# Moving the normalisation of the convolution's output by a block, and the samples' transposes by one unit

## The chip, the cores and the metric

One Trainium2 chip; the same program runs on 8 of its cores, each with one of 8 prompt sequences and 16 of 128 samples. There is no traffic between cores. The metric is the device time of the slowest core in microseconds; the median of three runs is taken. A core has engines that run their own instruction lists in order and wait for each other through semaphores: TensorE (PE in the profile, its weight loads PEld), VectorE (DVE), ScalarE (ACT), GpSimd (POOL) and SyncE (SP), which issues DMA transfers.

## What is computed

One layer of a decoder, for 8 x 2048 prompt positions and 128 sample positions, model width 1024, cut to what matters here:

```python
h = _rmsnorm(x, norm_g)
z = h @ w_in
a_val, a_gl, a_gate, b_u, b_v, b_gate = jnp.split(z, ...)      # 1024 columns each
a_in = a_val * jax.nn.sigmoid(a_gl)
a_conv = _depthwise_conv_valid(concatenate([conv_buf, a_in]), conv_w, conv_b)   # 31 taps
a_out = jax.nn.silu(_layernorm(a_conv, a_ln_g, a_ln_b)) * jax.nn.silu(a_gate)
vn = _layernorm(b_v, b_ln_g, b_ln_b)                            # per 128-position chunk, 8 heads
gated = einsum("hts,ncshd->ncthd", tril(w_s), vn) + b_s
b_out = b_u * gated * jax.nn.silu(b_gate)
y = x + jnp.concatenate([a_out, b_out], axis=-1) @ w_out
```

A final RMSNorm follows. Further outputs are the last rows of a_in and of b_v.

## The kernel before, in words

Each core holds its 2048 positions and 16 samples as xT, features on partitions. The program goes through stages, and TensorE's list is the backbone: the inputs are normalised and transposed (x_transposes(p), six parts, and x_transposes_sample for the 16 samples); gate(s, p) computes the SiLU gate of the convolution branch for four weight slots s and seven column parts p, where the last part also holds the samples; conv_in and conv make the convolution; v_tile makes b_v. Then come eight heads h with five column blocks b each, and at last the output projection, out_proj(n).

A head on TensorE is spatial(h,0), head_in(h,0), head_in(h,1), spatial(h,1), head_in(h,2), head_in(h,3), head_in(h,4); in head 0 each spatial stands behind block 0 or 2 instead. head_in of blocks 0 to 2 has 16 matmuls of 512 columns, of blocks 3 and 4 16 of 264. Each unit writes one of four PSUM buffers (pp), which `Pairs.take` (L36) hands out in turn: a unit waits until the reader of the unit four places earlier in TensorE's list is done. The reader of head_in(h,b) is VectorE's head_u(h,b); the reader of spatial(h,j) is VectorE's pair spatial(h,2j), spatial(h,2j+1), which writes tm.

For each block ScalarE runs head_gate(h,b) (SiLU of the gate half, L701, into sgb), VectorE then head_u (times u, L977, into ug), and head_mix (tm times ug, L1002, into mixB). Every engine runs in the order of its list, so an instruction that waits holds back all behind it.

Between the heads stands the rest of the convolution's LayerNorm. Its result lies in Y, 16 slices f of 128 x 1024. VectorE normalises f = 0 to 7 (conv_norm, L966), ScalarE f = 8 to 15 (conv_norm, L707). Both use lnb, which VectorE's conv_norm_shift (L961) writes once; ScalarE's norm of f = 8 waits for it. SP's sixteen DMA transposes (transpose_conv_out, L1393) start when all sixteen norms are done (`dve_nrm` 8 and `act_nrm` 8); the first two make chunk 0. ScalarE's ln_silu(i) (L718) takes the two halves of a chunk, and VectorE's mix_a (L1063) multiplies them into mixA; CHUNKS says behind which block each chunk stands, chunk 0 behind block (1,3), chunk 1 behind (2,2). ln_silu(0) waits for the two transposes of chunk 0 (`d_yt[0]` 32) and also for `dve_lt` 2: it overwrites a buffer that VectorE's sample_last_tap (L1028, L1031) reads. sample_norm_scale behind (2,1) uses the tap's result.

The order before: VectorE has the shift and norms 0, 1 behind head_mix(0,1), norms 2, 3 behind (0,2), 4, 5 behind (0,3), 6, 7 and the last tap behind (1,0). ScalarE has norms 8, 9 behind head_gate(0,1), 10, 11 behind (0,2), 12, 13 behind (0,3), 14, 15 behind (0,4).

The samples' transposes: x_transposes_sample on TensorE (L364) and the eight copies of x_out_sample on ScalarE (L633, `act_xt` 7), which gate(0,6) needs, stand behind gate(3,4); behind them come gate(0,5) and gate(0,6). Their input is VectorE's x_apply(16) (L843).

Of the kernel before, what the change touches and what calls it, by code (L numbers as in the profile page):

```python
# [74 lines left out]
def bf16_of(tile):  # L75

    return tile[:].bitcast(BF16)
# [7 lines left out]
def build_program():  # L85
# [30 lines left out]
    with es:  # L116
# [217 lines left out]
        def _(pe):  # L334
# [6 lines left out]
            def x_transposes(p):  # L341
                col, n, t0, nt = PARTS[p]
                if nt == 2:
                    bk = bf16_of(pairs.take(pe, ("xt", p, 0), act_xt, p + 1, dve_xt, p + 1))
                    halves = [bk[:, 0:1024], bk[:, 1024:2048]]
                else:
                    halves = [bf16_of(pairs.take(pe, ("xt", p, 0), act_xt, p + 1)),
                              bf16_of(pairs.take(pe, ("xt", p, 1), dve_xt, p + 1))]
                if p == 0:
                    pe.wait_ge(pool_c, 2)  # L350
                for i in range(nt):
                    t = t0 + i
                    pe.wait_ge(dve_xh, t + 1)
                    for k in range(8):
                        c = (k % 4) * n + i * 128
                        ins = pe.transpose(out=halves[k // 4][:, c:c + 128], in_=xh[:, t % 4, k * 128:(k + 1) * 128],  # L356
                                           identity=ident[:])
                    ins.then_inc(pe_xt, 1)

            def x_transposes_sample():  # L360
                bk = bf16_of(pairs.take(pe, "xts", act_xt, 7))
                pe.wait_ge(dve_xh, 17)
                for k in range(8):
                    ins = pe.transpose(out=bk[:, k * 16:k * 16 + NS], in_=xh[0:NS, 0, k * 128:(k + 1) * 128],  # L364
                                       identity=ident[0:NS, 0:NS])
                ins.then_inc(pe_xt, 1)

            def feature_major(bk, s, col, n):

                for j in range(2):  # L370
                    for k in range(8):
                        ins = pe.matmul(out=bk[:, j * 512:j * 512 + n], lhsT=ring[:, s, k, j * 128:(j + 1) * 128],  # L372
                                        rhs=xT[:, k, col:col + n], start=(k == 0), stop=(k == 7))
                return ins

            def gate(s, p):
                i = G_ORDER.index((s, p))
                bk = pairs.take(pe, ("g", s, p), act_sg, i + 1)
                if p == 0:
                    pe.wait_ge(dve_wc, s + 1)  # L380
                if s == 0:
                    pe.wait_ge(act_xt, p + 1)
                    if p < 6:
                        pe.wait_ge(dve_xt, p + 1)
                feature_major(bk, s, G_COLS[p][0], G_COLS[p][1]).then_inc(pe_g, 1)
# [185 lines left out]
            gate(1, 4)  # L571
            x_transposes(5)
            gate(2, 4)
            gate(3, 4)
            x_transposes_sample()
            for s in range(4):
                gate(s, 5)
                gate(s, 6)
# [30 lines left out]
        def _(act):  # L609
# [8 lines left out]
            def x_out(p):  # L618
                col, n, t0, nt = PARTS[p]
                act.wait_ge(pe_xt, t0 + nt)  # L620
                if p == 0:
                    act.wait_ge(d_vec, 16)
                bk = bf16_of(pairs.of["xt", p, 0])
                for k in range(4):
                    ins = act.activation(out=xT[:, k, col:col + n], in_=bk[:, k * n:(k + 1) * n], func=AF.Copy,
                                         scale=ng[:, k:k + 1])
                ins.then_inc(act_xt, 1)

            def x_out_sample():
                act.wait_ge(pe_xt, 17)  # L630
                bk = bf16_of(pairs.of["xts"])
                for k in range(8):
                    ins = act.activation(out=xT[:, k, SEQ:NTOK], in_=bk[:, k * 16:k * 16 + NS], func=AF.Copy,  # L633
                                         scale=ng[:, k:k + 1])
                ins.then_inc(act_xt, 1)

            def gate(s, p):
                col, n = G_COLS[p]
                act.wait_ge(pe_g, G_ORDER.index((s, p)) + 1)
                act.activation(out=mixA[:, 2 * s:2 * s + 2, col:col + n],  # L640
                               in_=pairs.of["g", s, p][:].rearrange("p (a b) -> p a b", a=2)[:, :, 0:n],
                               func=AF.Silu).then_inc(act_sg, 1)
# [50 lines left out]
            def head_gate(h, b):  # L693
                n = h * 5 + b
                cols = U_COLS[b][1]
                act.wait_ge(pe_b, n + 1)
                if n >= 2:
                    act.wait_ge(dve_ug, n - 1)
                else:
                    act.wait_ge(d_cvp, 16)  # L700
                act.activation(out=sgb[:, n % 2, 0:cols], in_=pairs.of["b", h, b][:, 0:cols],  # L701
                               func=AF.Silu).then_inc(act_gb, 1)

            def conv_norm(f):
                if f == 8:
                    act.wait_ge(dve_ln, 2)
                act.activation(out=Y[:, :, f, :], in_=Y[:, :, f, :], func=AF.Identity, scale=lr[:, f:f + 1],  # L707
                               bias=lnb[:, f:f + 1]).then_inc(act_nrm, 1)
# [13 lines left out]
            def ln_silu_sample():  # L722
                act.wait_ge(dve_slf, 2)
                act.activation(out=slS[:], in_=slf[:], func=AF.Silu).then_inc(act_lns, 1)
# [70 lines left out]
            gate(1, 4)  # L795
            x_out(5)
            gate(2, 4)
            gate(3, 4)
            x_out_sample()
            for s in range(4):  # L800
                gate(s, 5)
                gate(s, 6)
# [11 lines left out]
            for h in range(8):  # L814
                for b in range(4):
                    head_gate(h, b)
                    if h == 0 and b:
                        conv_norm(6 + 2 * b)
                        conv_norm(7 + 2 * b)
                    if (h, b) in CHUNKS:  # L820
                        ln_silu(2 * CHUNKS[h, b])
                        ln_silu(2 * CHUNKS[h, b] + 1)
                    if h == 6 and b == 0:
                        ln_silu_sample()
                head_gate(h, 4)
                if h == 0:
                    conv_norm(14)
                    conv_norm(15)
            for n in range(16):
                y_square(n)  # L830
            y_square_last()
# [5 lines left out]
        def _(dve):  # L837
# [127 lines left out]
            def conv_norm(f):  # L965
                dve.tensor_scalar(out=Y[:, :, f, :], in0=Y[:, :, f, :], scalar1=lr[:, f:f + 1], scalar2=lnb[:, f:f + 1],  # L966
                                  op0=ALU.mult, op1=ALU.add).then_inc(dve_nrm, 1)
# [230 lines left out]
            for h in range(8):  # L1198
                for b in range(4):
                    if h == 0:  # L1200
                        head_u(h, b)
                    if b % 2 == 0:
                        spatial(h, b)
                        spatial(h, b + 1)
                    if h:
                        head_u(h, b)
                    head_mix(h, b)
                    if h == 0 and b:
                        if b == 1:
                            conv_norm_shift()  # L1210
                        for f in range(2 * b - 2, 2 * b):
                            conv_norm(f)
                    if h == 1 and b == 0:
                        conv_norm(6)
                        conv_norm(7)
                        sample_last_tap()
                    if h == 2 and b == 1:
                        sample_norm_scale()
                    if h == 3 and b == 1:
                        sample_norm()  # L1220
                    if h == 5 and b == 1:
                        sample_affine()
                    if (h, b) in CHUNKS:
                        mix_a(CHUNKS[h, b])
                head_u(h, 4)
                head_mix(h, 4)
                if h == 6:
                    dve.wait_ge(act_lns, 1)
                    dve.tensor_tensor(out=mixA[:, :, SEQ:NTOK], in0=slS[:], in1=mixA[:, :, SEQ:NTOK],
                                      op=ALU.mult).then_inc(dve_mas, 1)  # L1230
# [345 lines left out]
```

## Time and profile before

| | us |
|---|---|
| median of three runs (517.47 to 517.88) | 517.85 |
| the profiled execution, slowest core | 515.83 |
| its span, core 2, first to last instruction | 514.3 |
| spans of cores 0, 1, 3 | 513.1, 512.4, 512.0 |
| spans of cores 4, 5, 6, 7 | 512.7, 513.9, 513.9, 512.5 |
| TensorE busy (97% of the span) | 499.5 |
| VectorE, ScalarE, GpSimd busy | 299.4, 177.0, 89.0 |

The profile shows one execution, and its own time is 2.0 us below the median of the runs. Times in its rows count from the start of the core's span. A row of the timeline gives the start, the length, the engine, the line of the kernel, the operation with the tiles that it writes and reads, the number of instructions merged into the row, and in brackets how long the engine stood idle before and what ended that. Where several instructions are merged, the length runs from the first start to the last end. The record of a matmul can be missing: a unit of 32 matmuls that is shown as x31 may have begun one matmul, 0.216 us, earlier than its row.

### The profile page before, as it was taken

To read this page: it belongs to the slowest core of one execution; us is meant where nothing else is said; L and a number is where in the kernel's file an instruction comes from. 1 tells how busy PE (TensorE), PEld (TensorE's weight loads), DVE (VectorE), ACT (ScalarE), POOL (GpSimd) and SP (SyncE) were. 2 spreads that over 40 slices of the span, in tenths; PEclk is the share of its full clock that TensorE was granted. 3 is DMA by queue.
4 is the path that set the end of the run, shared out by engine and by line. 5 is a ranking of instruction groups with operands and counts; after the bars stand their busy time and mean duration, and the time that the engine had idled before them with its cause. 6 is when DMAs were issued, how large, how long until landed. Compare 5 with 4: busy or idle time off the path is not lost.

```text
span 514.3 us, 9188 instructions; the slowest of 8 cores (512.0 to 514.3 us)
## 1 busy us (share of the span) xinstructions
PE 499.5 (97%) x3309; PEld 300.6 (58%) x3339; DVE 299.4 (58%) x629; ACT 177.0 (34%) x257; POOL 89.0 (17%) x122
## 2 busy tenths in 40 slices
PE   7999999999999999999999999999999999999994
PEld 3679577666767767655544566555555444444443
DVE  1545336224585699867589788766765343334534
ACT  2768642111111111144234754547451111111112
POOL 2113111017054071031123100021000000000000
PEclk9999999999999999999999999999999999999999
DMA  7997958807244172350010679988422643334532
GB/s 205 332 330 220 209 154 126 186 19 138 47 84 84 32 112 56 73 94 13 1 52 11 119 103 133 157 117 148 76 35 65 196 149 138 142 114 164 190 143 83
DMA packets 49808, 62.39 MB, mean 121 GB/s; under 512 B 36059, under 2 KB 36619, under 8 KB 49219
## 3 DMA queue, kind: packets, MB, share of 16 engines
q1 hardware_dynamic: 43843, 45.30, 32.7%
q0 software_dynamic: 5632, 16.25, 20.1%
q8 instruction: 27, 0.44, 0.4%
q10 hardware_dynamic: 288, 0.24, 0.1%
q14 instruction: 18, 0.15, 0.1%
HBM read 60.16 MB, written 11.13 MB: 139 GB/s over the span
## 4 chain that ended last, share of the span: by engine, by line
PE 90%; DMA 4%; issue 2%; DVE 1%; ACT 1%; SPq 1%; POOLq 0%; DVEq 0%; ACTq 0%
PE pp L372 29%; PE pp L417 22%; PE pp L527 20%; PE pp L457 11%; PE pp L431 4%; DMA s_wst<-w_in 4%; PE pp L481 1%; PE pp L356 1%; SPq L1369 1%; PE pp L539 1%; PE pp L410 0%; PE pp L510 0%; ACT s_xT L633 0%; ACT s_Y L707 0%; DVE s_ring L848 0%
## 5 line engine op out<-in xcount | busy, mean ns | idle before, releaser
L372 PE MATMUL pp<-s_xT,s_ring 128*128 128x512 bf16 (+2 forms) x1071 | 170.6, 317 | 4.1 <-DVE s_xT L858 1.0
L372 PEld LDWEIGHTS pp<-s_xT,s_ring 128*128 128x128 bf16 x1088 | 105.0, 98 | 63.3 <-issue 4.9
L417 PE MATMUL pp<-s_ring,s_xT 128*128 128x512 bf16 x384 | 85.0, 380 | 0.0
L417 PEld LDWEIGHTS pp<-s_ring,s_xT 128*128 128x128 bf16 x384 | 54.5, 145 | 25.9
L527 PE MATMUL pp<-s_WO,s_mixA 128*128 128x512 bf16 x232 | 56.0, 379 | 0.5 <-issue 0.2
L651 ACT ACTIVATE s_th<-pp 128x512 f32<-128x512 f32 x32 | 19.1, 598 | 108.2 <-PE pp L417 108.2
L527 PE MATMUL pp<-s_WO,s_mixB 128*128 128x512 bf16 x238 | 56.3, 380 | 0.1
L879 DVE SCALAR_TENSOR_TENSOR s_X<-s_th,pp 128x256 bf16<-128x256 f32 x64 | 24.0, 415 | 48.1 <-ACT s_th L651 48.1
L750 ACT ACTIVATE s_yjunk<-s_yb 128x1024 bf16<-128x1024 f32 (+1 forms) x16 | 16.9, 1057 | 89.6 <-DVE s_yb L1075 89.6
L893 DVE TENSOR_SCALAR s_T<-s_Wl,s_M 128x384 bf16<-128x384 bf16 x128 | 41.9, 400 | 0.0
L1269 POOL TENSOR_SCALAR s_rowsf<-s_X 32x2048 f32<-32x2048 bf16 x6 | 32.3, 5376 | 47.6 <-DVE s_aS L874 47.3
L527 PEld LDWEIGHTS pp<-s_WO,s_mixB 128*128 128x128 bf16 x240 | 23.5, 98 | 28.3
L527 PEld LDWEIGHTS pp<-s_WO,s_mixA 128*128 128x128 bf16 x240 | 23.4, 98 | 28.1 <-issue 0.2
L701 ACT ACTIVATE s_sgb<-pp 128x512 f32<-128x512 f32 (+1 forms) x40 | 20.0, 509 | 51.1 <-PE pp L372 47.2
L1075 DVE TENSOR_TENSOR s_yb<-pp,s_yb 128x1024 f32<-128x1024 f32 x15 | 18.3, 1223 | 30.9 <-PE pp L527 30.9
L690 ACT ACTIVATE s_vhat<-pp,s_smv 128x1024 bf16<-128x1024 f32 x16 | 19.1, 1203 | 37.9 <-POOL s_smv L1337 37.9
L457 PE MATMUL pp<-s_ring,s_xT 128*128 128x512 bf16 x128 | 30.3, 380 | 0.0
L457 PE MATMUL pp<-s_vW,s_xT 128*128 128x512 bf16 x128 | 30.2, 379 | 0.0
L1243 POOL TENSOR_TENSOR s_smy<-s_smy,s_mhalf 128x1 f32<-128x1 f32 (+1 forms) x17 | 9.3, 548 | 117.8 <-DVE s_smy L1121 113.1
L977 DVE TENSOR_TENSOR s_ug<-pp,s_sgb 128x512 f32<-128x512 f32 (+1 forms) x40 | 23.2, 581 | 9.8 <-ACT s_sgb L701 9.6
L417 PE MATMUL pp<-s_vW,s_xT 128*128 128x512 bf16 x128 | 27.8, 380 | 0.0
L925 DVE BATCH_NORM_STATS2 s_smv<-pp 128x6 f32<-128x512 f32 x32 | 20.6, 686 | 11.9 <-PE pp L457 11.9
(136 smaller groups left out, 511.1 us busy)
## 6 DMA issues: line engine op xcount, KB each, us to landing
s_xf<-x SPq DMA_DIRECT2D x16, 512.0 KB, 15.9
s_ring<-w_in POOLq DMA_DIRECT2D x16, 512.0 KB, 7.4
s_yb<-x SPq DMA_DIRECT2D x16, 512.0 KB, 4.4
y<-s_yb SPq DMA_DIRECT2D x15, 512.0 KB, 2.9
s_wst<-w_in SPq DMA_DIRECT2D x4, 1024.0 KB, 17.8
s_WO<-w_out POOLq DMA_DIRECT2D x8, 512.0 KB, 8.9
s_vW<-w_in POOLq DMA_DIRECT2D x4, 512.0 KB, 10.8
s_st<-st SPq DMA_DIRECT2D x4, 480.0 KB, 12.3
```

Of the source, the lines that this page charges most:

```text
L372: ins = pe.matmul(out=bk[:, j * 512:j * 512 + n], lhsT=ring[:, s, k, j * 128:(j + 1) * 128], rhs=xT[:, k, col:col + n], start=(k == 0), st ...
L417: ins = pe.matmul(out=bk[:, j * 512:(j + 1) * 512], lhsT=xT[:, k, 2 * u + j:SEQ:PH], rhs=w, start=(k == 0), stop=(k == 7))
L431: ins = pe.matmul(out=bk[:, g * 128:(g + 1) * 128].rearrange("p (c f) -> p c f", f=PH)[:, :, 0:n], lhsT=XT[:, c2 % 2, 8 * q + g, 16 - d:16 ...
L457: ins = pe.matmul(out=bk[0:P, half * 512:(half + 1) * 512], lhsT=xT[:, k, col:col + P], rhs=w, start=(k == 0), stop=(k == 7))
L527: ins = pe.matmul(out=bk[0:P, half * 512:(half + 1) * 512], lhsT=m[:, k % 8, col:col + P], rhs=WO[:, k, half * 512:(half + 1) * 512], star ...
L651: act.activation(out=th[:, n % 2, :, :], in_=bk[:].rearrange("p (a b) -> p a b", a=2)[:, :, 0:256], func=AF.Tanh, scale=0.5).then_inc(act_ ...
L701: act.activation(out=sgb[:, n % 2, 0:cols], in_=pairs.of["b", h, b][:, 0:cols], func=AF.Silu).then_inc(act_gb, 1)
L879: dve.scalar_tensor_tensor(out=X[:, c2 % 2, :, p * 8:(p + 1) * 8], in0=th[:, n % 2, j, :].rearrange("p (g c) -> p g c", c=8), scalar=1.0, ...
L893: ins = dve.tensor_scalar(out=T[:, i % 2, :, c, :], in0=Wl[:, c2 % 2, q * n:(q + 1) * n].rearrange("p (g l) -> p g l", l=LAGS), scalar1=M8 ...
L925: dve.bn_stats(out=vbn[0:P, t, 6 * half:6 * half + 6], in_=v[0:P, half * 512:(half + 1) * 512]).then_inc(dve_bn, 1)
L977: dve.tensor_tensor(out=ug[:, n % 2, 0:cols], in0=pairs.of["b", h, b][:, 512:512 + cols], in1=sgb[:, n % 2, 0:cols], op=ALU.mult).then_inc ...
L1269: pool.tensor_scalar(out=rowsf[96:128, :, :].rearrange("q p (g c) -> q g p c", c=8), in0=X[96:128, c2 % 2, 16 * j:16 * j + 16, :].rearrang ...
```

## The change

VectorE's conv_norm_shift and norms 0, 1 move behind head_mix(0,2), norms 2, 3 behind (0,3), 4, 5 behind (1,0), 6, 7 behind (1,1); the last tap moves behind (1,2). ScalarE's norms 8, 9 move behind head_gate(0,2), 10, 11 behind (0,3), 12, 13 behind (0,4), 14, 15 behind (1,0). The samples' transposes and their copies move ahead of gate(3,4). No instruction is added or removed.

```diff
@@ TensorE; the same two lines move in ScalarE's list (x_out_sample)
             gate(2, 4)
+            x_transposes_sample()
             gate(3, 4)
-            x_transposes_sample()
@@ ScalarE
                     head_gate(h, b)
-                    if h == 0 and b:
-                        conv_norm(6 + 2 * b)
-                        conv_norm(7 + 2 * b)
+                    if h == 0 and b >= 2:
+                        conv_norm(4 + 2 * b)
+                        conv_norm(5 + 2 * b)
+                    if h == 1 and b == 0:
+                        conv_norm(14)
+                        conv_norm(15)
...
                 head_gate(h, 4)
                 if h == 0:
-                    conv_norm(14)
-                    conv_norm(15)
+                    conv_norm(12)
+                    conv_norm(13)
@@ VectorE
                     head_mix(h, b)
-                    if h == 0 and b:
-                        if b == 1:
+                    if h == 0 and b >= 2:
+                        if b == 2:
                             conv_norm_shift()
-                        for f in range(2 * b - 2, 2 * b):
-                            conv_norm(f)
-                    if h == 1 and b == 0:
-                        conv_norm(6)
-                        conv_norm(7)
+                        conv_norm(2 * b - 4)
+                        conv_norm(2 * b - 3)
+                    if h == 1 and b < 2:
+                        conv_norm(4 + 2 * b)
+                        conv_norm(5 + 2 * b)
+                    if h == 1 and b == 2:
                         sample_last_tap()
```

## Rows read from the trace of the kernel before

**Rows 1.** Stages: stretch, its length, busy PE, PEld, DVE, ACT, POOL, clock, DMA.

```profile
320.00:504.00 184.00, 182.90 (x1034) 94.02 (x1051) 95.28 (x146) 57.49 (x73) 15.01 (x26) 1.00 0.51 130
```

**Rows 2.** List of waits, TensorE, core 2: us in total, times, longest.

```profile
PE pp L372 <- DVE s_tm L989: 0.9, 1, 0.9
```

**Rows 3.** Timeline around the samples' transposes, core 2.

```profile
61.00 6.85 PE L372 MATMUL pp<-s_xT,s_ring 128*128 128x512 bf16 x31
...
62.64 0.73 DVE L843 TENSOR_SCALAR s_xh<-s_xf,s_smx 16x1024 bf16<-16x1024 f32 x1
...
68.08 1.98 PE L372 MATMUL pp<-s_xT,s_ring 128*128 128x264 bf16 x16
...
68.87 1.42 ACT L633 ACTIVATE s_xT<-pp,s_vec 128x16 bf16<-128x16 bf16 x8
...
70.44 12.76 PE L372 MATMUL pp<-s_xT,s_ring 128*128 128x264 bf16 x112 [0.39 <-ACT s_xT L633]
```

**Rows 4.** Timeline of TensorE, heads 0 to 2, core 2 (L481 is spatial).

```profile
278.69 7.07 PE L372 MATMUL pp<-s_xT,s_ring 128*128 128x512 bf16 x31
...
289.65 0.61 PE L481 MATMUL pp<-s_wsT,s_vhat 128*128 128x128 bf16 x8
...
297.87 0.61 PE L481 MATMUL pp<-s_wsT,s_vhat 128*128 128x128 bf16 x8
...
305.37 0.61 PE L481 MATMUL pp<-s_wsT,s_vhat 128*128 128x128 bf16 x8
...
313.17 7.22 PE L372 MATMUL pp<-s_xT,s_ring 128*128 128x512 bf16 x47
```

**Rows 5.** Timeline of VectorE, same stretch, core 2.

```profile
284.80 0.69 DVE L1002 TENSOR_TENSOR s_mixB<-s_tm,s_ug 128x512 bf16<-128x512 f32 x1 [0.17 <-DVE s_ug L977]
...
288.69 0.69 DVE L977 TENSOR_TENSOR s_ug<-pp,s_sgb 128x512 f32<-128x512 f32 x1 [2.01 <-ACT s_sgb L701]
289.30 1.40 DVE L989 SCALAR_TENSOR_TENSOR s_tm<-pp,s_vec,s_Cm 128x512 f32<-128x512 f32 x2
290.62 0.68 DVE L1002 TENSOR_TENSOR s_mixB<-s_tm,s_ug 128x512 bf16<-128x512 f32 x1
291.22 1.00 DVE L966 TENSOR_SCALAR s_Y<-s_Y,s_sml 128x1024 bf16<-128x1024 bf16 x2
...
297.99 1.00 DVE L966 TENSOR_SCALAR s_Y<-s_Y,s_sml 128x1024 bf16<-128x1024 bf16 x2
298.90 1.20 DVE L1028 TENSOR_TENSOR s_w30B<-s_w30B,s_aS 16x1024 f32<-16x1024 f32 x1
...
301.42 0.67 DVE L977 TENSOR_TENSOR s_ug<-pp,s_sgb 128x512 f32<-128x512 f32 x1
```

**Rows 6.** Timeline of ScalarE, same stretch, core 2.

```profile
282.46 0.60 ACT L701 ACTIVATE s_sgb<-pp 128x512 f32<-128x512 f32 x1 [1.21 <-PE pp L372]
285.67 2.37 ACT L707 ACTIVATE s_Y<-s_Y,s_sml 128x1024 bf16<-128x1024 bf16 x2 [2.61 <-DVE s_sml L961]
287.95 0.57 ACT L701 ACTIVATE s_sgb<-pp 128x512 f32<-128x512 f32 x1
...
304.17 4.25 ACT L718 ACTIVATE s_sl<-s_yt,s_vec 128x1024 bf16<-128x1024 bf16 x2
308.31 0.38 ACT L701 ACTIVATE s_sgb<-pp 128x264 f32<-128x264 f32 x1
```

**Rows 7.** Timeline: first transposes of core 2; then three rows of core 6.

```profile
299.12 6.34 SPq L1393 DMA_TRANSPOSE s_yt<-s_Y  x4
...
298.68 6.42 SPq L1393 DMA_TRANSPOSE s_yt<-s_Y  x4
305.55 4.20 ACT L718 ACTIVATE s_sl<-s_yt,s_vec 128x1024 bf16<-128x1024 bf16 x2 [1.73 <-DMA s_yt<-s_Y]
313.02 7.21 PE L372 MATMUL pp<-s_xT,s_ring 128*128 128x512 bf16 x48
```

**Rows 8.** Stretch behind the last matmul: length, PE busy, granted clock, DMA.

```profile
507.60:511.90 4.30, 0.00 (x0) 1.00 0.42 168
```

More of the change, by code:

```diff
@@ L797, in _ @@
             gate(2, 4)
+            x_out_sample()
             gate(3, 4)
-            x_out_sample()
             for s in range(4):
```

## The prediction

> **What bounds the kernel now.** I read the stages first (busy time by stretch): from 320 to 504 us TensorE is busy 182.90 of 184.00 us [rows 1], and the list of waits names only two short ones for TensorE after the start-up, 0.9 us for VectorE's spatial result (s_tm) [rows 2] and 0.39 us for ScalarE's sample columns (s_xT, L633) [rows 3]. So TensorE sets the end, nothing after 320 us gives lost time back, and each edit is worth the change in TensorE's idle time, one for one. Then I read the two places of the waits in order of time, engine by engine, because an edit that moves VectorE and ScalarE work by a block matters only through what TensorE waits for next. All times are of core 2, the slowest, if no other is named.
>
> **Samples' transposes.** Now gate(0,5) is followed by a gap of 0.39 us, until ScalarE's eight sample copies (68.87, 1.42 us long) are done; the next matmul starts at 70.44 [rows 3]. After the change the transposes run when gate(2,4) ends, 61.00 + 16 x 0.216 = 64.45. Their input, x_apply(16), is done at 62.64 + 0.73 = 63.37 [rows 3], 1.08 us ahead, so no new wait there. ScalarE copies them out behind gate(2,4)'s SiLU, some 3 us before they are wanted, while TensorE is in gate(3,4). The transposes cost TensorE the same in either place. The PSUM buffer that they take is that of gate(1,4), long read, and gate(3,4) takes the buffer of x_transposes(5), whose copies are done before that too. The gap goes: 0.39 us as the profile counts it, 0.54 with the refilling of the pipeline (112 matmuls take 12.76 us [rows 3], so 128 from 68.08 would end 0.54 earlier). I take 0.45 off.
>
> **The stall at head_in(1,0) goes.** PSUM has four buffers, handed out in TensorE's order, so each unit waits for the reader of the unit four before. head_in(1,0) has spatial(0,1)'s buffer and waits for VectorE's second tm pair, which ends at 289.30 + 1.40 = 290.70 [rows 5]. It is late because ScalarE, behind the shift, spent 285.67 to 288.0 on two norms before gate (0,2) at 287.95 [rows 6], though TensorE had that gate's input ready at 285.6. TensorE's spatial(1,0) starts at 289.65 and lasts 0.45, spatial(1,1) starts at 297.87 [rows 4], two units of 16 x 0.216 = 3.455 later than head_in(1,0): that one began at 290.96 instead of 290.10, a loss of 0.86. After the change no norm stands ahead of gate (0,2). A gate starts 3.77 after its head_in (278.69 to 282.46) [rows 4, 6]; head_in(0,2) starts at 282.15, so its gate is at 285.92, done at 286.52, head_u at 286.68, tm from 287.29, done at 288.69. That is 1.4 us ahead of need: the 0.86 goes, for the moment.
>
> **What is late next.** The shift moves behind head_mix(0,2), to 286.68 + 0.61 + 1.32 = 288.61 for the mix [rows 5]. From a mix to ScalarE's first norm is 0.87 now (284.80 to 285.67) [rows 5, 6], so norm 8 starts at 289.48, having kept ScalarE's queue shut since 286.5, with gates (0,3), (0,4), (1,0), (1,1) behind it. Before gate (1,1) now stand four pairs of norms, 2.28 each (285.67 to 287.95), and three gates, 0.48, 0.28 and 0.28 (0.57 and 0.38 less an overlap of 0.1) [rows 6]: gate (1,1) starts at 289.48 + 4 x 2.28 + 1.04 = 299.64, not when its input is there, at about 297.3. TensorE stands these delays: head_u(0,3) is done at about 292.7, wanted at 293.55; the tm pair of head 1 at about 297.2, wanted at 297.45; the second at 304.2, wanted at 304.5. The last two are close, and cost at most 0.3, which the larger stall below swallows.
>
> VectorE: head_u(1,1) 299.64 + 0.60 + 0.17 = 300.41, mix 0.86 later, the last two norms 0.60 after that, 301.87, done 1.00 later at **302.87**; now they are done at 297.99 + 1.00 = 298.99 [rows 5]. All sixteen DMA transposes of the norms wait on SP's queue for this moment, so they start 3.9 us later. ScalarE's ln_silu(0), behind gate (1,3), waits for the first two transposes and also for the last tap, which this change moves behind head_mix(1,2): tm pair from 302.78 (0.09 overlap), 1.32, head_u 0.86, mix 0.61, tap from 305.57, lasting 2.52 + 0.08 [rows 5], done at 308.17. The transposes: now ln_silu starts 304.17 - 299.12 = 5.05 after the first issue [rows 6, 7] without waiting, so they need no more; 303.00 + 5.05 = 308.05. Both say that ln_silu starts at about **308.3**, 4.1 us later than now; the two waits have nearly equal ends, so repairing one alone would not help.
>
> Behind ln_silu(0) and (1) ScalarE has gate (1,4); behind the two mix_a halves VectorE has head_u(1,4), mix and the tm pair of spatial(2,0). TensorE's spatial(2,1) wants the former's buffer, head_in(2,2) the latter's. Core 6 shows the price already: there the transposes were late, ln_silu started at 305.55 after a wait of 1.73, and head_in(2,2) started at 313.02 [rows 7], 7.47 later, which is where the tm pair then let it start. So head_in(2,2) starts at 308.3 + 7.47 = 315.77. Without a stall it would be at 313.17 - 0.86 = 312.31 [rows 4]. The new stall is 3.46, in two parts (before spatial(2,1) and before head_in(2,2)), against 0.86 removed: **+2.6**.
>
> Afterwards the same order repeats: the samples' norm scale in block (2,1) and the second chunk in (2,2) follow with the same steps from the later base as now, and TensorE is later by as much. SP's later transposes have room: the two of chunk 1 are issued right behind the first two, and are wanted a head later. On POOL's queue, load_slot(22, 2) stands behind the power for the samples and starts some 3 us later, for a slot wanted at head 6; the w_out loads stand behind the last transposes and then behind ScalarE, for the output projection. I cost these at nothing; their cover is at least a head of 14.9 us (297.87 to 305.37 is half of one [rows 4]).
>
> **Sum.** -0.45 + 2.6 = +2.15 with transposes as quick as on core 2. On core 6 the pass came 305.55 - 298.68 = 6.87 after the first issue [rows 7]: that would make ln_silu start at 309.87 and the sum 1.57 more, +3.7. One more of the eight cores waits for its transposes now, the other six do not. The kernel's time is its slowest core's, and three cores lie within 0.4 us, so one late landing among them is about as likely as none; I add 0.5: **+2.65**. The profiled execution took 515.83 (span 514.3); the median of the runs is 517.85. The edits change idle time inside the span, so I add the sum to the median: **520.5**. Bounds: 520.0 - 0.7 (errors in a chain of some twenty steps, 0.3, and the samples' gap at 0.54 with no landing late) up to 521.6 + 0.6 (the w_in load for slot 1, which POOL issues when head_in(1,4) ends, would meet the first transposes).
>
> **TensorE's clock.** From 507.6 to 511.9 no matmul ran and the granted clock stayed at 1.00, the level of 2.4 GHz [rows 8]; the two parts of the new stall are under 2 us each, so I let the matmuls behind them run at full rate. The Trainium skill, "TensorE: Matmul & The Clock Gate", Part 1, says that the array's clock is halved by default and that only activity frees it, so idle stretches between bursts can bring the lower level back. By that rule the stall would cost more than itself; by the row it would not, and the row decides.
>
> **Rivals.**
> (a) Faster: ln_silu's delay stays covered. TensorE waits only if ln_silu starts after 312.31 - 7.47 = 304.84. Then the two removed stalls are the whole effect, -0.45 - 0.86 = -1.3, 516.5. It needs the last norm pair done by 299.8, and the tap too; for it speaks that now (304.17) core 2 has 0.7 of room there, against it that gate (1,1) alone moves beyond 299. 0.06.
> (b) No difference: ln_silu starts near 306.2, where the new stall equals what is removed, 517.9. That needs both transposes to land in one flight and the tap to be earlier by 2 us, for example if the norms on ScalarE overlap more than the 2.28 shown. 0.09.
> (c) The forecast, early or late landing: 0.83. It has 519.3 to 522.2 by itself.
> (d) The clock falls after the stall. A stretch at half rate loses half its length; taking the 4.3 us of the row as that stretch, 2.2 more, 522.7. 0.02.
> That the change does not do what it says is excluded: it only reorders instructions in three queues.
>
> **How the numbers follow.** 0.2% is 1.04 us, about what a measurement of this kernel can tell from no change. Faster 0.06 (a), same 0.09 (b), slower 0.85 (c and d). The range 518.8 to 522.2 takes (c) whole with the upper end of (b).
>
> **What would show it.** TensorE's wait for L633 gone; the wait for s_tm gone at head_in(1,0) but back at head_in(2,2), with one for s_ug (head_u(1,4)) before spatial(2,1), 3 to 5 us in all; ln_silu(0) idle some 4 to 6 us before its start, released by the tap or a transpose; first transposes at about 303 minus 0.45. Were TensorE free of waits between 300 and 316, the chain from gate (1,1) to the last norm would be wrong; were ln_silu to start at 308 with no stall behind it, the count of buffers would be.

## The result and the profile after

The changed kernel took 524.52 us (median), the kernel before 517.47 in the same comparison: ratio 1.0135, 95% interval 1.012 to 1.015, so it is slower, by some 7.0 us. The forecast was slower by 2.65, 520.5, with an upper end of 522.2; the time lies 2.3 us above that end. The direction held, and the size was too small by more than half.

The page of the changed kernel, its slowest core (the digits of PEclk are the granted clock in 40 slices):

```profile
span 523.0 us, 9218 instructions; the slowest of 8 cores (515.7 to 523.0 us)
...
PE 506.8 (97%) x3339; PEld 302.8 (58%) x3339; DVE 300.0 (57%) x629; ACT 177.6 (34%) x257; POOL 89.2 (17%) x122
...
PEclk9899999999999999999999998999999999999999
```

TensorE is still the engine that sets the end. The list of waits of that core, core 5 (engine, line, what it waited for: us in total, times, longest):

```profile
...
PE pp L372 <- DVE s_ring L851: 2.0, 1, 2.0
...
PE pp L481 <- DVE s_ug L980: 1.5, 1, 1.5
PE pp L372 <- DVE s_tm L992: 1.4, 1, 1.4
...
PE pp L372 <- DVE s_ug L980: 0.3, 1, 0.3
```

The wait for ScalarE's sample copies (L633, [rows 3]) is gone. The wait for s_tm [rows 2] is no longer at head_in(1,0); it is back at a later place, and a new one for s_ug stands ahead of it. (The 2.0 for s_ring lies in the start-up, ahead of anything that the change touches.) The timeline of TensorE on core 5, where [rows 4] had one gap, shows the place:

```profile
299.90 0.61 PE L481 MATMUL pp<-s_wsT,s_vhat 128*128 128x128 bf16 x8
300.34 7.22 PE L372 MATMUL pp<-s_xT,s_ring 128*128 128x512 bf16 x48
307.40 0.61 PE L481 MATMUL pp<-s_wsT,s_vhat 128*128 128x128 bf16 x8
307.86 3.61 PE L372 MATMUL pp<-s_xT,s_ring 128*128 128x512 bf16 x16
311.81 3.61 PE L372 MATMUL pp<-s_xT,s_ring 128*128 128x512 bf16 x16 [0.34 <-DVE s_ug L980]
316.89 0.61 PE L481 MATMUL pp<-s_wsT,s_vhat 128*128 128x128 bf16 x8 [1.47 <-DVE s_ug L980]
318.89 8.90 PE L372 MATMUL pp<-s_xT,s_ring 128*128 128x512 bf16 x48 [1.39 <-DVE s_tm L992]
```

From spatial(1,1) at 299.90 to spatial(2,0) at 307.40 nothing is lost; then there are short gaps ahead of head_in(2,1), spatial(2,1) and head_in(2,2). The last row says more than its gap: the 48 matmuls of head_in(2,2) to head_in(2,4) (16 of 512 columns and 32 of 264, merged) take 8.90 us, where the 48 of the same blocks of head 1, at 300.34, take 7.22. Busy time by stretch on this core (length, then busy PE, PEld, DVE, ACT, POOL, then granted clock, DMA share, GB/s):

```profile
318.80:323.20 4.40, 4.31 (x13) 1.67 (x14) 3.90 (x7) 0.00 (x0) 0.00 (x0) 0.61 1.02 191
319.80:323.20 3.40, 3.40 (x10) 1.20 (x9) 3.08 (x6) 0.00 (x0) 0.00 (x0) 0.50 1.03 190
323.20:334.80 11.60, 11.60 (x77) 7.01 (x76) 8.75 (x17) 8.24 (x8) 1.14 (x2) 1.00 1.03 166
```

Behind the stall the granted clock is 0.61 in the mean of 4.4 us, and 0.50, the level of 1.2 GHz, in the last 3.4 of them; then it is back at 1.00. [Rows 1] had 1.00 in the mean of all 184 us.

A second profile of the same kernel, beside the experiments (521.80 against 515.12 us for the kernel before on that chip, ratio 1.0124, interval 1.0105 to 1.0144), is easier to account for, since it lacks core 5's longer start-up. It was put down ahead with this:

> The changed kernel once more, as it stands, beside the runs of the others. In its first profile one die also showed stretches at a granted clock of 0.81 near 36, 330 and 351 us. If those belong to the change, they are here again. If they came from elsewhere, they are not, and what remains is the stall (11.4 to 14.5 us from spatial(2,0) to head_in(2,2) instead of 7.8) and a fall to 0.50 behind it on at least half of the cores: ratio to the kernel before 1.012 to 1.015, as for the norms' part alone, less 0.4 us for the samples' part.

Its slowest core, core 1, is one where a transpose came late. Its timeline (SPq is SP's queue, PE L527 the output projection):

```profile
300.50 1.00 DVE L969 TENSOR_SCALAR s_Y<-s_Y,s_sml 128x1024 bf16<-128x1024 bf16 x2
...
301.64 10.49 SPq L1397 DMA_TRANSPOSE s_yt<-s_Y  x4
...
303.21 0.61 PE L481 MATMUL pp<-s_wsT,s_vhat 128*128 128x128 bf16 x8
...
303.92 0.53 POOL L1250 DMA_DIRECT2D s_ring<-w_in  x1 [14.27 <-PE pp L372]
...
305.93 1.21 DVE L1034 TENSOR_TENSOR s_w30B<-s_w30B,s_tS 16x1024 f32<-16x1024 f32 x1 [0.17 <-DVE s_w30B L1031]
...
310.08 4.14 ACT L718 ACTIVATE s_sl<-s_yt,s_vec 128x1024 bf16<-128x1024 bf16 x2 [7.96 <-DMA s_yt<-s_Y]
...
315.50 1.01 PE L481 MATMUL pp<-s_wsT,s_vhat 128*128 128x128 bf16 x8 [4.26 <-DVE s_ug L980]
317.50 8.73 PE L372 MATMUL pp<-s_xT,s_ring 128*128 128x512 bf16 x46 [0.98 <-DVE s_tm L992]
...
400.95 1.24 PE L527 MATMUL pp<-s_WO,s_mixA 128*128 128x512 bf16 x5
```

The last tap (L1034) is done at 307.14, but ln_silu (L718) waits for a transpose until 310.08. For the end of the heads, the first row of the output projection on core 2 in the timeline of the kernel before:

```profile
394.88 1.46 PE L527 MATMUL pp<-s_WO,s_mixA 128*128 128x512 bf16 x6
```

From spatial(2,0) to head_in(2,2) core 1 now takes 317.50 - 303.21 = 14.29 us; before it was 313.17 - 305.37 = 7.80 [rows 4]: **6.49** of stall. From head_in(2,2) to the output projection it takes 400.95 - 317.50 = 83.45; before it was 394.88 - 313.17 = 81.71. This stretch holds the same matmuls and no wait of note, and TensorE's row by stretch has the clock at 0.50 from the stall up to 320.90 (length, busy PE, granted clock, DMA share, GB/s):

```profile
314.20:320.90 6.70, 4.41 (x17) 0.50 1.04 195
```

So the clock's fall costs **1.74**. The account is -0.45 (samples) - 0.86 (old stall) + 6.49 + 1.74 = +6.9; measured are +6.4 by the ratio (0.0124 x 515.12) and +6.7 by the medians.

### The profile page after: what moved, and what is told of

Same layout as the page of the kernel before. It is cut to its first block, busy times and chain, and to the rows that moved or that the text cites. A ratio compares the mean times of both kernels' runs of the same rounds, so it can differ in the third digit from the quotient of the medians.

```text
span 523.0 us, 9218 instructions; the slowest of 8 cores (515.7 to 523.0 us)
## 1 busy us (share of the span) xinstructions
PE 506.8 (97%) x3339; PEld 302.8 (58%) x3339; DVE 300.0 (57%) x629; ACT 177.6 (34%) x257; POOL 89.2 (17%) x122
## 4 chain that ended last, share of the span: by engine, by line
PE 92%; DMA 3%; issue 1%; DVE 1%; ACT 1%; SPq 1%; POOLq 0%; DVEq 0%; ACTq 0%
PE pp L372 32%; PE pp L417 21%; PE pp L527 20%; PE pp L457 11%; PE pp L431 4%; DMA s_wst<-w_in 3%; PE pp L481 1%; PE pp L356 1%; PE pp L539 1%; SPq L1373 0%; PE pp L410 0%; ACT s_sl L718 0%; PE pp L510 0%; DVE s_ring L851 0%; PE pp L444 0%
## 5 line engine op out<-in xcount | busy, mean ns | idle before, releaser
L372 PE MATMUL pp<-s_xT,s_ring 128*128 128x512 bf16 (+2 forms) x1088 | 177.9, 325 | 4.5 <-DVE s_ring L851 2.0
L372 PEld LDWEIGHTS pp<-s_xT,s_ring 128*128 128x128 bf16 x1088 | 107.3, 100 | 67.9 <-issue 12.4
L527 PE MATMUL pp<-s_WO,s_mixA 128*128 128x512 bf16 x240 | 56.7, 379 | 0.0
L527 PE MATMUL pp<-s_WO,s_mixB 128*128 128x512 bf16 x240 | 56.7, 379 | 0.0
L527 PEld LDWEIGHTS pp<-s_WO,s_mixB 128*128 128x128 bf16 x240 | 23.5, 98 | 28.3
L527 PEld LDWEIGHTS pp<-s_WO,s_mixA 128*128 128x128 bf16 x240 | 23.4, 98 | 28.1 <-issue 0.2
```

The source lines that it names most:

```text
L527: ins = pe.matmul(out=bk[0:P, half * 512:(half + 1) * 512], lhsT=m[:, k % 8, col:col + P], rhs=WO[:, k, half * 512:(half + 1) * 512], star ...
```

## The experiments

The theory after the result, in two parts: (A) on half of the cores the transposes come later than the forecast allowed, because they meet the w_in load of slot 1 that POOL issues when head_in(1,4) ends; (B) the stall costs TensorE its clock for a few us. The rival put the loss elsewhere: in the samples' part, or in something that happens in any case behind head 2. Ratios are to the kernel before on the same chip, with 95% intervals. Line numbers are those of the changed kernel; in the kernel that computes a half three times, lines behind L372 are one higher, and the kernel with the tap alone moved has those of the kernel before (the tap L1028 and L1031, tm L989).

**One part of the change at a time.** The samples' part alone, added to the kernel before:

```diff
             gate(2, 4)
+            x_transposes_sample()
             gate(3, 4)
-            x_transposes_sample()
```

> The kernel before with the samples' part of the change alone. Theory 1 (the norms' part makes the whole loss, through a stall before head_in(2,2) and a fall of TensorE's clock behind it): TensorE's wait for L633, 0.39 us, is gone, the rest of the profile is as before, the clock stays at 1.00 from start to end, and the time is 0.2 to 0.6 us below the kernel before (ratio 0.9990, not beyond 0.9985 to 0.9998). Theory 2 (the clock levels of 0.50 and 0.81 come with the chip and the day, not with the change): stretches at 0.81 near 36, 330 and 351 us are seen here too. A third possibility, that the samples' part itself costs time: slower than before by 1 us or more.

Measured: 514.95 against 515.16 us, 0.9991 (0.998 to 1.0002), that is -0.5 us by the ratio (-0.2 by the medians) with an interval from -1.0 to +0.1, so by the time alone no change is not excluded. The wait for L633 is gone and the old s_tm wait is still there. The norms' part alone is the changed kernel with these lines put back (and x_out_sample likewise):

```diff
-            x_transposes_sample()
             gate(3, 4)
+            x_transposes_sample()
```

> The kernel before with the norms' part of the change alone. Theory 1: spatial(2,0) to head_in(2,2) takes 11.4 to 14.3 us as in the changed kernel instead of 7.8, the clock falls to 0.50 right behind it on most cores, and the time is 7 to 8 us above the kernel before (ratio 1.0135 to 1.0155). Theory 2: the same stall, +2.5 to +4, and the clock falls on no core or on cores that do not follow the stall (ratio 1.005 to 1.008).

Measured: 522.35 us, 1.0133 (1.0115 to 1.0151), with a granted clock below 1.00 between 312 and 325 us on seven of eight cores. So the loss is in the norms' part. On core 5, the one whose clock held, head_in(2,2) to the output projection takes 81.71 us as before; on the others it takes 83.0 to 84.0.

**The tap alone.** Norms where they were before, only the last tap moved to block 2 of head 1:

```diff
                     if h == 1 and b == 0:
                         conv_norm(6)
                         conv_norm(7)
+                    if h == 1 and b == 2:
                         sample_last_tap()
```

> The kernel before with only the last tap moved, from behind head_mix(1,0) to behind head_mix(1,2); norms and transposes stay as early as before. By the same steps as in the prediction the tap ends at about 306.9, ln_silu(0) starts at 307.0 instead of 304.2 and head_in(2,2) at 314.5 instead of 313.17: a stall of 1.3 to 1.6 us on every core that late transposes do not make longer. If the clock falls behind any stall, 1.3 to 1.7 more on those cores (ratio 1.0050 to 1.0065); if only a longer one brings it down, the time is +1.2 to +1.6 (ratio 1.0022 to 1.0032) and the clock stays at 1.00. If the tap's place did not matter, ratio 1.000.

Measured: 517.48 us, 1.0034 (1.0021 to 1.0048). Timeline of ScalarE and TensorE, core 0:

```profile
306.76 4.19 ACT L718 ACTIVATE s_sl<-s_yt,s_vec 128x1024 bf16<-128x1024 bf16 x2 [3.09 <-DVE s_w30B L1031]
...
314.23 7.21 PE L372 MATMUL pp<-s_xT,s_ring 128*128 128x512 bf16 x47 [1.39 <-DVE s_tm L989]
```

and TensorE by stretch (length, busy PE, granted clock, DMA share, GB/s):

```profile
312.00:325.00 13.00, 11.51 (x80) 1.00 0.98 182
```

The tap by itself holds ln_silu back and makes a stall at the same place: 314.23 is 9.46 behind spatial(2,0), 1.66 more than the 7.80 of before, on all eight cores. With a stall of this size the clock stayed at 1.00 on all eight.

**The load that meets the transposes.** In the changed kernel, one wait of POOL ahead of the load for slot 1:

```diff
-            pool.wait_ge(pe_b, 10)
+            pool.wait_ge(pe_b, 12)
```

> The changed kernel, with POOL's load of weight slot 1 for head 5 issued two blocks later (after head_in(2,1) instead of head_in(1,4)), so that its packets no longer run while the first two transposes land. Theory A (the load delays the second transpose): it lands 1.3 to 2.0 us behind the first on all eight cores instead of 1.9 to 5.0, spatial(2,0) to head_in(2,2) takes 11.3 to 11.6 us everywhere, now bound by the last tap, the clock still falls on most cores, and the time is 1.5 to 3 us below the changed kernel (ratio to the kernel before 1.007 to 1.011). Theory B (the lateness comes from instruction fetches or from the transposes themselves): the second transpose lands as late as before on about half of the cores and the time stays at 1.012 to 1.015.

Measured: 519.37 us against 515.09, 1.0078 (1.0064 to 1.0093). Beside the changed kernel's 1.0124 and 1.0135 that is 0.0046 to 0.0057 less, 2.4 to 2.9 us; the intervals do not meet (the lowest end of the two is 1.0105). The transposes of s_yt on core 1, first in the changed kernel's second profile (ns of an issue on SP's queue, lowest, median, highest; then us from issue to landing):

```profile
L1397 SPq DMA_TRANSPOSE s_yt<-s_Y x4: 1290/1320/6425, 301.6 to 305.7; - x4
...
DMA to landing us min/median/max: 3.3/7.7/8.9
```

then with the later load:

```profile
L1397 SPq DMA_TRANSPOSE s_yt<-s_Y x4: 1293/1305/1312, 301.4 to 305.4; - x4
...
DMA to landing us min/median/max: 3.3/3.4/3.9
```

The timeline of that core with the later load:

```profile
306.96 4.18 ACT L718 ACTIVATE s_sl<-s_yt,s_vec 128x1024 bf16<-128x1024 bf16 x2 [5.12 <-DVE s_w30B L1034]
...
311.51 0.53 POOL L1250 DMA_DIRECT2D s_ring<-w_in  x1 [22.14 <-PE pp L372]
...
312.43 0.61 PE L481 MATMUL pp<-s_wsT,s_vhat 128*128 128x128 bf16 x8 [1.46 <-DVE s_ug L980]
314.42 7.21 PE L372 MATMUL pp<-s_xT,s_ring 128*128 128x512 bf16 x48 [1.39 <-DVE s_tm L992]
```

With the load out of the way a transpose lands 3.4 us after its issue (median) instead of 7.7, and ln_silu is released by the tap, 2.84 us earlier in its own idle time (5.12 for 7.96). It is so on every core: the median landing is 5.7 to 7.9 us on the eight cores of the second profile and 3.4 to 3.6 with the later load. So the load slows the transposes on all cores; on those that count as early the second one still lands before the tap is done, and ln_silu waits for the tap. The stall is 3.68 to 4.03 on all eight cores. Part A holds, and the other source that the expectation named, instruction fetches or the transposes themselves, is not needed: only the load was moved. What I had expected of the clock did not come: it fell on three of eight cores, not on most, in this execution, the fastest of four; in two of the others five cores have a mean clock of 0.995 or less, here two of the three. On those three, head_in(2,2) to the output projection takes 83.0 to 83.4 us; on the five others, 81.71.

**TensorE kept busy through the stall.** In the changed kernel head_in(2,1) computes its second half three times, into the same place:

```diff
-            def feature_major(bk, s, col, n):
+            def feature_major(bk, s, col, n, order=(0, 1)):
...
-                for j in range(2):
+                for j in order:
...
-                feature_major(bk, s, U_COLS[b][0], U_COLS[b][1]).then_inc(pe_b, 1)
+                feature_major(bk, s, U_COLS[b][0], U_COLS[b][1],
+                              (0, 1, 1, 1) if (h, b) == (2, 1) else (0, 1)).then_inc(pe_b, 1)
```

> The changed kernel, in which head_in(2,1) computes its second half three times over (the same values; 16 extra matmuls, 3.46 us), so that TensorE works while it would wait for head_u(1,4) and the tm pair of head 2. The late readers stay as late. Theory 1: spatial(2,0) to head_in(2,2) takes as long as in the changed kernel or up to 0.3 us more, but the clock stays at 1.00 behind it on the cores with the shorter stall, head_in(2,2) to the output projection takes 81.7 us as before instead of 83.0 to 85.6, and the time is 1.5 to 3.5 us below the changed kernel (ratio to the kernel before 1.006 to 1.010). Theory 2: the clock falls all the same, and the time is that of the changed kernel or up to 0.3 us above it.

Measured: 521.67 us, 1.0114 (1.0098 to 1.013). Timeline of TensorE on core 1 (three rows; the 32 matmuls of the first are head_in(2,1) with its two repeats) and then on core 2, its slowest, where ln_silu waited 8.45 us for a transpose (two rows):

```profile
305.93 7.07 PE L372 MATMUL pp<-s_xT,s_ring 128*128 128x512 bf16 x32 [0.34 <-DVE s_ug L981]
312.83 0.61 PE L482 MATMUL pp<-s_wsT,s_vhat 128*128 128x128 bf16 x8
313.28 7.22 PE L372 MATMUL pp<-s_xT,s_ring 128*128 128x512 bf16 x48
...
315.57 0.61 PE L482 MATMUL pp<-s_wsT,s_vhat 128*128 128x128 bf16 x8 [1.36 <-DVE s_ug L981]
317.78 8.46 PE L372 MATMUL pp<-s_xT,s_ring 128*128 128x512 bf16 x45 [1.60 <-DVE s_tm L993]
```

TensorE by stretch on the same two cores, in the same order:

```profile
312.00:325.00 13.00, 13.00 (x89) 1.00 1.08 181
...
312.00:325.00 13.00, 10.04 (x55) 0.87 1.05 200
```

The wanted work is as late as in the changed kernel (core 1's head_in(2,2) is 11.77 behind spatial(2,0), where the changed kernel's cores with early transposes have 11.5), but the clock now stays at 1.00 on seven of eight cores: here work in place of idleness kept it. The median core's span fell from 518.2 us (second profile) to 515.6; over the four executions of each kernel it is 517.8 to 518.5 and 515.6 to 516.4. The kernel's time is not clear of the changed kernel's (1.0124, 1.0105 to 1.0144), and it missed the expected 1.006 to 1.010: the slowest core is the one on which the repeats did not fill the stall: it idled before both rows, and its clock fell. So part B is shown on the cores, not in the kernel's time, which hangs on the latest transpose.

**More room.** The first chunk's ln_silu behind gate (2,0) instead of (1,3):

```diff
-CHUNKS = {(1, 3): 0, (2, 2): 1, (3, 0): 2, (3, 3): 3, (4, 2): 4, (5, 0): 5, (5, 3): 6, (6, 2): 7}
+CHUNKS = {(2, 0): 0, (2, 2): 1, (3, 0): 2, (3, 3): 3, (4, 2): 4, (5, 0): 5, (5, 3): 6, (6, 2): 7}
```

> The changed kernel, with chunk 0 (its two ln_silu and mix_a) moved from behind block (1,3) to behind block (2,0), so that gate (1,4) and the tm pair of head 2 no longer stand behind the late transposes and the late tap. Theory 1: no wait over 0.4 us for TensorE between 300 and 330 us, the clock stays at 1.00, and both removed stalls count: 516.2 to 516.8, ratio 0.9975 to 0.9985 against the kernel before. Theory 2: the stall is gone too, but stretches at 0.81 or 0.50 remain and keep the time 2 to 5 us above that. If it is still more than 1 us slower than before with no stall shown, the moved norms cost time in another way.

Measured: 515.96 against 515.16 us, 1.001 (1.0 to 1.002). The wait right before head_in(2,2) is gone, spatial(2,0) to head_in(2,2) takes 8.31 us (0.51 more than in the kernel before), and the clock behind it is 1.00 on all cores, but the gain that I expected is not there. Timeline of ScalarE and TensorE, core 1:

```profile
310.40 4.22 ACT L718 ACTIVATE s_sl<-s_yt,s_vec 128x1024 bf16<-128x1024 bf16 x2 [2.17 <-DMA s_yt<-s_Y]
...
320.20 0.61 PE L481 MATMUL pp<-s_wsT,s_vhat 128*128 128x128 bf16 x8 [1.40 <-DVE s_tm L992]
```

On cores 1 and 4 the transposes are late still, and with the later chunk the wait stands one head on, before spatial(3,0); their spans are 514.3 and 514.6, the others' 510.8 to 512.1. If the load causes that, the same kernel with the load later must win it back:

```diff
-            pool.wait_ge(pe_b, 10)
+            pool.wait_ge(pe_b, 12)
```

> The changed kernel with chunk 0 behind block (2,0) and the load of slot 1 two blocks later. Where the first of these alone left a stall of 1.5 us before spatial(3,0) on two cores with a late second transpose, theory A expects none now: 0.5 us of stall before spatial(2,1) on all cores, nothing else, the clock at 1.00, ratio 0.9978 to 0.9992. Theory B: as with chunk 0 alone, ratio 1.000 to 1.002.

Measured: 514.02 against 515.09, 0.9981 (0.9972 to 0.999), and no wait before spatial(3,0) on any core. Last, in the changed kernel with its load where it was, every chunk one or more blocks later and the tap at head 2:

```diff
-CHUNKS = {(1, 3): 0, (2, 2): 1, (3, 0): 2, (3, 3): 3, (4, 2): 4, (5, 0): 5, (5, 3): 6, (6, 2): 7}
+CHUNKS = {(2, 2): 0, (3, 0): 1, (3, 3): 2, (4, 2): 3, (5, 0): 4, (5, 3): 5, (6, 1): 6, (6, 3): 7}
...
-                    if h == 1 and b == 2:
+                    if h == 2 and b == 0:
                         sample_last_tap()
```

> The changed kernel with all eight chunks about one place later (chunk 0 behind block (2,2), the last behind (6,3)) and the last tap behind block (2,0); the load of slot 1 as in the changed kernel. All late results have a block or two of room, also with late transposes. Expected: no stall over 0.3 us after the start-up on any core, the clock at 1.00, both removed stalls count, ratio 0.9968 to 0.9982 (-0.9 to -1.6 us). If w_out, whose last loads stand behind the last chunks, comes late, a wait of TensorE at the start of the output projection shows it.

Measured: 513.53 against 515.09, 0.9972 (0.9963 to 0.9982): faster than both kernels. The timeline of TensorE on core 3, its slowest, has no gap there:

```profile
303.18 0.61 PE L481 MATMUL pp<-s_wsT,s_vhat 128*128 128x128 bf16 x8
...
310.54 0.61 PE L481 MATMUL pp<-s_wsT,s_vhat 128*128 128x128 bf16 x8
310.99 7.22 PE L372 MATMUL pp<-s_xT,s_ring 128*128 128x512 bf16 x48
```

The change thus gives about the 1.3 us of the two removed waits (0.86 and 0.45; 1.4 by the ratio, 1.6 by the medians, interval 0.9 to 1.9), once what hangs on the norms is given the time.

## Why the prediction was wrong

Step by step:

- **Samples' transposes, -0.45**: held in the profile, where the wait is gone; the time alone, -0.5 with an interval up to +0.1, agrees but does not show it.
- **The stall at head_in(1,0) goes, -0.86**: held. Spatial(1,0) to spatial(1,1) takes 7.36 us on every core, before 8.22 (297.87 - 289.65 [rows 4]).
- **What is late next**: the chain held. In the second profile the last norms end 300.50 + 1.00 = 301.50, 13.14 behind spatial(1,0); the forecast had 302.87 - 289.65 = 13.22. Where the transposes are early, ln_silu is released by the tap, as worked out, and the stall is 3.67 to 3.73 for a forecast of 3.46 (in three places, with 0.34 ahead of head_in(2,1), where two were named). The two waits were named as having nearly equal ends, and on about half of the cores each was the last.
- **Sum, the term for a late landing: failed in size.** It was 0.5 in the sum and 2.8 on the slowest core of the second profile (6.49, where the early cores have 3.7). I took 1.57 for it, from core 6 before [rows 7], put a third of it into the sum as a chance, and gave the w_in load no more than 0.6 at the upper end. The late cores stall 4.6 to 6.7 us, 1 to 3 more than the early ones; four or five of eight cores were late in each profile of this order, and the kernel's time is that of the slowest, so the term has to go in whole. The cause is the one that the bound named: before, the load was issued at 306.07 on core 2 (row below), when the two transposes of chunk 0 had landed (ln_silu started at 304.17 without a wait [rows 6]); in the new order it is issued 2.3 us behind the first of them (301.64, 303.92). I had named the meeting and priced it without a row in which a load and a transpose run at the same time. It is worth 2.4 to 2.9 us, by the run with the load later, with what it adds to the clock's fall.

```profile
306.07 0.53 POOL L1246 DMA_DIRECT2D s_ring<-w_in  x1 [15.13 <-PE pp L372]
```

- **TensorE's clock: failed.** I let the matmuls behind the stall run at full rate, because of 4.3 us without a matmul at 1.00 [rows 8], and gave rival (d) 0.02: nothing in the sum, 1.74 on the slowest core of the second profile. The fall came on most cores, and cost 1.3 to 2.3 us on each (norms' part alone, and second profile); (d)'s price of 2.2 was near, its chance was not. The stretch of [rows 8] ended just ahead of the answer. In the same trace, still without a matmul, the next 2.3 us of core 2 are at 0.50, and core 3 is at 0.50 after 1.9 us at 1.00 (first row core 2, then two of core 3; length, busy PE, granted clock, DMA share, GB/s):

```profile
512.00:514.30 2.30, 0.00 (x0) 0.50 0.34 130
...
505.60:507.50 1.90, 0.00 (x0) 1.00 0.69 278
507.60:512.00 4.40, 0.00 (x0) 0.50 0.31 120
```

So the kernel before already showed the clock falling behind idleness, on one core after 1.9 us of it, less than the stall that was forecast. The Trainium skill, "TensorE: Matmul & The Clock Gate", Part 1, says that the throttled state is the default and that activity releases the throttle. These rows and the run with TensorE kept busy (1.00 on seven of eight cores) agree with it.

On the slowest core of the second profile the account is 4.3 us above the forecast (6.9 for 2.65): 2.3 from the late landing, 1.7 from the clock, 0.2 from the chain.

The stall and the fall go together: of the cores with a stall of 1.66 us (the tap alone) none of 8 shows a fall; over the two profiles of the changed kernel, the norms' part alone and the later load, 12 of 19 with 3.7 to 4.0 do, and all 13 with 4.6 to 6.7. The two failed steps are linked, then: the late landing makes the stall longer, and in these profiles every core with the longer stall lost its clock too. Rivals (a) and (b) fell with the chain: ln_silu starts 18.9 us or more behind spatial(1,0), and the limit of cover was 304.84 - 289.65 = 15.19.

Two things stay open: why, with the load in the way and the transposes slower on all cores, the second of them lands before the end of the tap on some cores and up to 3 us behind it on others, and why a stall of 3.7 to 4.0 us cost the clock on some cores and not on others. Neither was tried by itself.

## What to carry to other kernels

When a step that issues a DMA is moved, list what else starts in its new window on every queue; a load that used to start after the transfer may now meet it, and the price then has to come from a run, not from a quiet row. A stall on a bound TensorE may cost twice, by its length and by the matmuls behind it at the lower clock (here 1.3 to 2.3 us on each core whose clock fell, and nothing behind the 1.66 us of the tap alone), and the sum is made for the core on which everything is latest. If a late result is moved later, its readers have to move with it: the same order of norms lost 1.2% with its readers where they were, and won 0.3% with them a few blocks on.

## What the runs showed that was not expected

- One 512 KB load on POOL's queue beside four DMA transposes took their landing from 3.4 to 7.7 us on core 1 (median of four) and the longest issue on SP's queue from 1.31 to 6.43 us; on the other seven cores the median was 3.4 to 3.6 us without the load and 5.7 to 7.9 beside it.
- Nearly the same rows went with a fall and without one: on core 5 of the first profile, with gaps of 1.47 and 1.39 us and eight matmuls in between, the clock fell; on core 1 of the run with the later load, with 1.46 and 1.39, it stayed at 1.00. What decides between them these runs do not show.
- In the first profile the cores 4 to 7 had short stretches at a granted clock of 0.81, a level beside the other two, one of them ahead of all that the change touches; none was in the second profile, so they are not laid to the change. On core 5, the slowest, two of them lie behind the stall, and head_in(2,2) to the output projection took 84.9 us there; so the first profile's time is not accounted for term by term. One of them, core 5:

```profile
334.80:338.80 4.00, 4.00 (x23) 2.00 (x22) 2.46 (x5) 2.23 (x2) 0.00 (x0) 0.81 0.60 108
```
